# Narrow parameter rows and rotary table, spread over the partitions by TensorE

## The diff under test

Two narrow tables replace the wide ones: 2 rows of three parameter vectors plus a 2 x 128 selector, and 32 rows of cos and sin plus a 32 x 128 selector. ScalarE's queue loads both at the start. TensorE multiplies the selector with each table (jobs RW, three of 512 columns, in place of the second warm-up; jobs CS, two of 512 columns, before UG), and ScalarE copies the results to where the wide tables were. The decay of k leaves the table and multiplies the scores by partition and head. VectorE forms these factors from the inverse squares ahead of the convolution. Core of the diff:

```diff
...
 CONSTS = [("ident", P), ("hmask", H), ("qdecay", T), ("causal", T), ("qmask", P), ("pick", NT), ("share", TOKS),
-          ("iota", NCAND)]
+          ("iota", NCAND), ("kdecay", WT * H)]
 PARAMS = [("g_mix", DC), ("g_ffn", DC), ("ln_g", CH), ("ln_b", CH), ("dwb", CH), ("dww", CH * TAPS), ("gn", H)]
 ROWP = [("bproj", HD), ("g_ffn", HD), ("g_fin", HD)]
+ROPE_COLS = 2 * SEQ + P
+ROW_COLS = 3 * HD + P
 
...
 Z_SLOTS = 8
-WARM = (4, 4)
+WARM = 4
 BATCHES = [range(g, g + 2) for g in range(0, TILES - 2, 2)] + [range(TILES - 2, TILES - 1), range(TILES - 1, TILES)]
...
 
-JOBS = [("XT", 2 * WT - 2), ("XT", 2 * WT - 1), ("Q", 0), ("RB", 0), ("UV", 0), ("UV", 1)]
-JOBS += [("XT", i) for i in range(2 * WT - 2)] + [("UG", 0), ("UG", 1), ("K", 0), ("K", 1), ("GR", 0), ("GR", 1)]
+JOBS = [("XT", 2 * WT - 2), ("XT", 2 * WT - 1), ("RW", 0), ("RW", 1), ("RW", 2), ("Q", 0), ("RB", 0), ("UV", 0), ("UV", 1)]
+JOBS += [("XT", i) for i in range(2 * WT - 2)] + [("CS", 0), ("CS", 1)] + [("UG", 0), ("UG", 1), ("K", 0), ("K", 1), ("GR", 0), ("GR", 1)]
 JOBS += [("GA", i) for i in range(4)] + [("SC", 0), ("SC", 1)] + [("G", i) for i in range(4)] + [("CM", 0), ("RO", 0)]
...
     top = [at_kb + 35]
+    thin_rows = at("thin_rows", [2, ROW_COLS], 56)
+    thin_rope = at("thin_rope", [HALF, ROPE_COLS], 36)
 
...
             load(i)
-        sp.dma_start(wide(cs[:, :, :]), rope).then_inc(rope_in, 16)
         for i in range(6, FIRST_LOAD["RO"] + 2):
             load(i)
-        sp.dma_start(rwp[:, :], rowp).then_inc(rowp_in, 16)
         for i in range(FIRST_LOAD["GB"], FIRST_LOAD["QT0"] + 2):
...
         pe.wait_ge(warm_in, 1)
-        warm(WARM[0])
+        warm(WARM)
 
...
         window(WT - 1)
-        warm(WARM[1])
+        pe.wait_ge(rowp_in, 16)
+        for i in range(3):
+            b = start(("RW", i))
+            end(pe.matmul(b, thin_rows[:, 3 * HD:], thin_rows[:, i * HD:(i + 1) * HD], start=True, stop=True))
         pe.wait_ge(xT_done, 2)
...
             window(tt)
+        pe.wait_ge(rope_in, 16)
+        for w in range(2):
+            b = start(("CS", w))
+            end(pe.matmul(b, thin_rope[:, 2 * SEQ:], thin_rope[:, w * SEQ:(w + 1) * SEQ], start=True, stop=True))
         columns("UG", 2, xT[:, :, SEQ - CW:], CW)
...
 
+        act.dma_start(thin_rows[:, :], rowp).then_inc(rowp_in, 16)
+        act.dma_start(thin_rope[:, :], rope).then_inc(rope_in, 16)
         squares(WT - 1)
...
         act.activation(rst3, r2[:, WT - 1:WT], ACT.Sqrt).then_inc(rt3_done, 1)
+        for i in range(3):
+            copy_out(("RW", i), rwp[:, i * HD:(i + 1) * HD]).then_inc(rw_done, 1)
+            free(("RW", i), rw_done, i + 1)
         for tt in range(WT - 1):
...
             squares(tt)
+        for w in range(2):
+            copy_out(("CS", w), cs[:, w, :]).then_inc(cs_done, 1)
+            free(("CS", w), cs_done, w + 1)
         act.wait_ge(ug_done, 1)
...
 
-        pool.wait_ge(rope_in, 16)
+        pool.wait_ge(cs_done, 2)
         for j in range(2):
...
         inverse_square(slice(0, WT - 1))
+
+        dve.wait_ge(cst_in, 16)
+        dve.wait_ge(r2_done, 2)
+        dve.tensor_tensor(rd[:, :, :], C("kdecay").rearrange("p (m h) -> p m h", h=H), bc(r2, 2, H), ALU.mult).then_inc(rd_done, 1)
+        dve.wait_ge(rd_done, 1)
+        dve.tensor_tensor(cmask[:, :, :], bc(rd[:, WT - 1, :], 2, T), bc(C("causal"), 1, H), ALU.mult).then_inc(cmask_done, 1)
 
...
 
-        dve.wait_ge(rope_in, 16)
+        dve.wait_ge(cs_done, 2)
         dve.wait_ge(qraw_done, 1)
...
 
-        dve.wait_ge(r2_done, 2)
+        dve.wait_ge(rd_done, 1)
+        dve.wait_ge(cmask_done, 1)
         for q in range(2):
...
                 scores = bank(("SC", q))[:, j * H * T:(j + 1) * H * T]
-                if mt < WT - 1:
-                    dve.tensor_scalar(scm[:, mt, :], scores, r2[:, mt:mt + 1], None, ALU.mult).then_inc(scm_done, 1)
-                else:
-                    dve.scalar_tensor_tensor(scm[:, mt, :].rearrange("p (h n) -> p h n", h=H), scores.rearrange("p (h n) -> p h n", h=H),
-                                             r2[:, mt:mt + 1], bc(C("causal"), 1, H), ALU.mult, ALU.mult).then_inc(scm_done, 1)
+                by_head = bc(rd[:, mt, :], 2, T) if mt < WT - 1 else cmask[:, :, :]
+                dve.tensor_tensor(scm[:, mt, :].rearrange("p (h n) -> p h n", h=H), scores.rearrange("p (h n) -> p h n", h=H),
+                                  by_head, ALU.mult).then_inc(scm_done, 1)
             free(("SC", q), scm_done, 2 * q + 2)
...
         "ident": np.eye(P), "hmask": (p[:, None] // HALF == np.arange(H)[None, :]),
-        "qdecay": decays(2 * np.arange(T)) / 8.0, "causal": (p[:, None] <= np.arange(T)[None, :] + P - T),
+        "qdecay": decays(np.arange(T)) / 8.0, "causal": (p[:, None] <= np.arange(T)[None, :] + P - T),
         "qmask": (p[:, None] // T == p[None, :] // T) & (p[:, None] % T // NT == r_share[None, :]),
...
         "iota": np.tile(np.arange(NCAND), (P, 1)),
+        "kdecay": decays(SEQ - T - np.arange(SEQ))[::HALF].reshape(H, WT, P).transpose(2, 1, 0).reshape(P, -1),
     }
...
     ang = (pos[:, None] * inv[None, :]).astype(np.float32).astype(np.float64)
-    return np.ascontiguousarray(np.stack([np.tile(f(ang).T, (H, 1)) * decays(SEQ - T - np.arange(SEQ)) for f in (np.cos, np.sin)], axis=1).reshape(P, -1).astype(np.float32))
+    copies = np.tile(np.eye(HALF), (1, H))
+    return np.ascontiguousarray(np.concatenate([np.cos(ang).T, np.sin(ang).T, copies], axis=1).astype(np.float32))
 
...
               a["ret_gn_g"][0].reshape(2, 2, P).transpose(2, 1, 0).reshape(P, -1)]
-    rowp = [halved(a["b_conv_proj"][0]), halved(a["rms_ffn_g"][0]), halved(a["rms_final_g"])]
+    halves_of = np.repeat(np.eye(2, dtype=np.float32), T, axis=1)
+    rowp = [v.reshape(2, HD) for v in (a["b_conv_proj"][0], a["rms_ffn_g"][0], a["rms_final_g"])] + [halves_of]
     shared = {
...
```

More of the change, by code:

```diff
@@ L253, in build @@
     small = more("small", [P, 48])
+    rd = more("rd", [P, WT, H])
+    cmask = more("cmask", [P, H, T])
     assert base + top[0] * KB <= nc.sbuf_usable_end, top[0]
@@ L310, in build @@
     idx_done, dot_done, weigh_done, rstf_done, fin_done, eps_done = (sem(n) for n in ("idx_done", "dot_done", "weigh_done", "rstf_done", "fin_done", "eps_done"))
+    rw_done, cs_done, rd_done, cmask_done = (sem(n) for n in ("rw_done", "cs_done", "rd_done", "cmask_done"))
     krot_done, sel_done, zero_done, pair_done = (sem(n) for n in ("krot_done", "sel_done", "zero_done", "pair_done"))
@@ L923, in _ @@
         free(("CV", 0), cvar_done, 1)
-        dve.wait_ge(rowp_in, 16)
+        dve.wait_ge(rw_done, 3)
         dve.wait_ge(gs_done, 1)
@@ L1203, in pairs @@
         return t.reshape(-1, 2, P, D).transpose(0, 2, 1, 3).reshape(-1, P, 2 * D)
-    def halved(v):
-        return np.repeat(v.reshape(2, 1, -1), T, axis=1).reshape(P, -1)
     w_in = a["w_in"][0]
```

## What the kernel has to compute

```python
h = rms_norm(x, rms_mix_g)
q, k, v, g_ret, u_val, u_gate, gate_a, gate_b = split(h @ w_in)
# retention, 4 heads of 64: rotary on q and k, causal scores times decay
q, k = rotary(q), rotary(k) * 64 ** -0.5        # cos/sin of position x frequency (32 of them)
o = sum over m <= n of gamma_h ** (n - m) * (q_n . k_m) * v_m   # gamma_h = 1 - 2 ** (-5 - h)
a = (silu(g_ret) * group_norm(o)) @ w_ret_proj
# convolution branch
c = u_val * sigmoid(u_gate)
c = silu(layer_norm(depthwise_conv31(c) + dw_b))
b = c @ w_conv_proj + b_conv_proj
x = x + (sigmoid(gate_a) * a + sigmoid(gate_b) * b) @ w_out
# experts: 8 heads x top 16 of 16384, rows of u and v gathered per token
hn = rms_norm(x, rms_ffn_g)
x = x + sum(gelu(hn . u[e]) * gate * v[e] for the 128 experts e of the token)
return rms_norm(x, rms_final_g)
```

## Where the time went without the edit

| | |
|---|---|
| Time, median of 3 runs | 339.29 us (338.5 to 344.24) |
| The profiled execution, its own span | 343.8 us (other cores from 336.6) |
| TensorE busy | 267.1 us, 78% |
| VectorE busy | 185.2 us, 54% |
| GpSimd busy | 73.9 us, 22% |
| ScalarE busy | 53.1 us, 15% |
| DMA | 108.09 MB, mean 314 GB/s |
| Parameter rows | 768 KB, landed 29.9 us after their issue |
| Rotary table | 512 KB, landed 27.1 us after its issue |
| Chain that ended last | DMA 45%, TensorE 30%, VectorE 17% |

### Its profile

How to read it: one execution, slowest core, us unless ns; L and a number is a source line. 1 busy time by engine, 2 the same in 40 slices (tenths; PEclk the granted TensorE clock), 3 DMA queues, 4 the chain that set the end, 5 groups by cost and what they waited for, 6 DMA issues and landing times.

```text
span 343.8 us, 4590 instructions; the slowest of 8 cores (336.6 to 343.8 us)
## 1 busy us (share of the span) xinstructions
PE 267.1 (78%) x1602; PEld 129.7 (38%) x1602; DVE 185.2 (54%) x718; ACT 53.1 (15%) x107; POOL 73.9 (22%) x95
## 2 busy tenths in 40 slices
PE   5998999799999876759695796677576566865764
PEld 4997544589446554113132231222111111211211
DVE  0233699491431484687556864797543343444351
ACT  3131013013420432030004000030000000000012
POOL 1000035000040044223222242324242224234000
PEclk9998999899999996587889787878988978689868
DMA  7999999999799999999999999999999999999950
GB/s 163 302 337 298 343 335 327 342 333 327 226 315 322 348 349 318 341 328 342 339 334 330 322 329 334 342 332 344 338 333 337 341 333 318 336 332 341 331 203 31
DMA packets 15862, 108.09 MB, mean 314 GB/s; under 512 B 1760, under 2 KB 2144, under 8 KB 3296
## 3 DMA queue, kind: packets, MB, share of 16 engines
q0 software_dynamic: 9360, 67.11, 57.8%
q1 hardware_dynamic: 6480, 40.69, 36.6%
HBM read 107.53 MB, written 0.26 MB: 314 GB/s over the span
## 4 chain that ended last, share of the span: by engine, by line
DMA 45%; PE 30%; DVE 17%; issue 2%; POOL 2%; SPq 2%; ACT 1%; DVEq 0%; ACTq 0%
DMA rows<-table,idx 39%; PE psum L619 7%; DVE cacc L873 6%; DMA wring<-weights 6%; PE psum L404 5%; DVE rows L1110 5%; PE psum L494 4%; PE psum L419 3%; PE psum L392 3%; PE psum L610 2%; POOL rows L785 2%; PE psum L483 2%; DVE picked L1048 1%; PE psum L516 1%; SPq L336 1%
## 5 line engine op out<-in xcount | busy, mean ns | idle before, releaser
L1110 DVE SCALAR_TENSOR_TENSOR rows<-rows,psum 128x1024 f32<-128x1024 f32 x64 | 78.1, 1221 | 67.5 <-DMA rows<-table,idx 62.6
L610 PE MATMUL psum<-hsplit,sel 64*128 64x512 f32 x256 | 53.8, 509 | 58.2 <-DVEq L809 58.1
L785 POOL DMA_INDIRECT rows<-table,idx x63 | 59.2, 940 | 154.7 <-PE psum L619 126.2
L619 PE MATMUL psum<-rows,wide_w 128*32 128x512 f32 x512 | 86.0, 804 | 0.0
L610 PEld LDWEIGHTS psum<-hsplit,sel 64*128 64x128 f32 x256 | 22.9, 218 | 106.6 <-DVEq L809 99.5
L735 ACT ACTIVATE ge<-dots 128x2 f32<-128x2 f32 (+1 forms) x33 | 6.7, 203 | 168.1 <-DVE rows L1110 167.9
L619 PEld LDWEIGHTS psum<-rows,wide_w 128*32 128x32 f32 x512 | 16.0, 129 | 43.3 <-issue 34.1
L873 DVE SCALAR_TENSOR_TENSOR cacc<-cpad,prm,cacc 128x64 f32<-128x64 f32 x120 | 30.2, 332 | 0.1
L392 PE MATMUL psum<-xT,wring 128*128 128x96 f32 (+1 forms) x160 | 20.0, 290 | 1.6 <-DMA wring<-weights 1.6
L392 PEld LDWEIGHTS psum<-xT,wring 128*128 128x128 f32 x160 | 20.0, 207 | 2.0 <-issue 1.8
L404 PE MATMUL psum<-wring,hT 128*64 128x512 f32 (+1 forms) x96 | 18.0, 524 | 0.0
(11 more groups left out here) (169 smaller groups left out, 221.6 us busy)
## 6 DMA issues: line engine op xcount, KB each, us to landing
wring<-weights SPq DMA_DIRECT2D x34, 1024.0 KB, 21.5
xr<-xw SPq DMA_DIRECT2D x4, 512.0 KB, 16.6
keyT<-keys SPq DMA_DIRECT2D x1, 1024.0 KB, 14.4
rows<-table,idx POOLq DMA_INDIRECT x63, 18.5
rwp<-rowp SPq DMA_DIRECT2D x1, 768.0 KB, 29.9
cs<-rope SPq DMA_DIRECT2D x1, 512.0 KB, 27.1
out<-x SPq DMA_DIRECT2D x1, 256.0 KB, 2.0
cst<-consts SPq DMA_DIRECT2D x1, 165.0 KB, 12.5
```

The costliest lines, as they stand in the source:

```text
L610: mm = pe.matmul(psum[:, BANK["BC", g][half], :], sel[tok, g % NT, :], hsplit[tok, part, :], start=(part == 0), stop=(part == 1))
L619: mm = pe.matmul(psum[q * 32:(q + 1) * 32, ACC, :], wide_w[:, g % Z_SLOTS, th, NT - 1 - n:NT - 1 - n + T // 2], rows[:, slot, 1, half * HD ...
L785: pool.indirect_dma_start(rows[:, g % G_SLOTS, :, :].rearrange("p a d -> p (a d)"), None, table, bass.IndirectOffsetOnAxis(idx[:, g // SNT ...
L1110: dve.scalar_tensor_tensor(u, u, 1.0, psum[:, b:b + 2, :].rearrange("p b d -> p (b d)"), ALU.mult, ALU.mult, accum_out=dots[:, g:g + 1]).t ...
```

## Forecast, written ahead of the run

Up to the expert rows a TensorE and VectorE chain was taken to set the end, the gather stage moving with it. Gate product +1.0 us and VectorE 0.3 us gave +1.3, 340.6; expected 340.5 us, between 337.5 and 344.

## On the chip

The kernel now needs 2.5% more time.

The changed kernel took 349.64 us (median of 4 runs, 348.95 to 350.73), the kernel before 340.34 us beside it: ratio 1.0249, 95% interval 1.0208 to 1.029, slower by about 8.5 us. The predicted range ended at 344.

The account below looks back on a forecast made before the run.

Parts of the forecast that it names:

- The start of the gate product, forecast 1 us later,: TensorE ahead of the convolution taps: passes, rotary work and idle time sum to +0.5 to +1.9 us, say +1.0.
- Two-row matmuls that do not bring TensorE up to speed, 6 us, 346.5: Strongest way to a slower end: Q and UV run on at the early pace; slower by over 2% given 0.05.
- The three passes at -0.9 to +1.7 us: TensorE, in place of the second warm-up's 3.62 us: 2.7 us at K's pace, 5.3 at the slow pace.
- The two rotary passes at 1.8 us: TensorE between the windows and the gate product: 4 x 0.44 = 1.8 us, against 1.6 us of idle time there.
- the idle time of 1.6 us: TensorE's idle time ahead of the gate product, 27.77 - 26.16 us, set against the rotary passes.
- VectorE's products at 0.3 us: Two small VectorE products ahead of the convolution taps, about 0.3 us, adding directly to the chain.
- The saved transfers bring nothing: Some 1.1 MB less, 3.4 us of DMA time, only widens the DMA dip between 80 and 90 us: term zero.

## Review

### Why the prediction was wrong

The main cause, with its number: the three passes that spread the parameter rows multiply 2 rows, they took the place of a warm-up of 128 rows, and behind them TensorE ran Q at 7.1 us instead of 3.8 and UV at about 9.2 instead of 7.3. With the same passes padded by zeros to 128 rows the kernel's ratio to the kernel before fell from 1.0249 to 1.012, that is 4.4 of the 8.5 us. The reverse holds too: the old kernel with nothing changed but its second warm-up on 2 rows slowed by 1.0115 (1.0087 to 1.0144) and showed the same Q and UV. In the changed kernel the granted clock reads 0.50 through all of Q on five of the eight cores.

Point by point:

- **The start of the gate product, forecast 1 us later,** is the step that failed. It moved by about 8.1 us (medians of the cores, 27.1 and 35.3). The sum had only the length of the passes in it and put the lengthening of Q and UV at nothing, which was 5.2 us. In medians, Q starts 2.8 us later, Q is 3.3 us longer, UV 1.9, the rotary passes add 1.9; the idle time ahead of the gate product absorbed a part.
- **Two-row matmuls that do not bring TensorE up to speed, 6 us, 346.5** had been named as the strongest way to a slower end, and given a small chance (0.05 for slower by over 2%). This was the way taken, to about 349. Its own size was near, 3.3 + 1.9 = 5.2 us. The error was to call it unlikely, and not to add to it the slow end of the three passes' range.
- **The three passes at -0.9 to +1.7 us** against the warm-up: the slow end was right on the slowest core. They took 5.48 us, against 3.62. Over the cores the warm-up had taken 1.9 to 3.6 us (median 3.1), so the typical price was 2.4 us, more than the forecast's 1.7. Seven cores took 5.1 to 5.5 us for the passes; one, which entered them at the fast pace, took 3.84, and lost that pace within them. Padded to 128 rows and behind a wait of 1.9 to 3.5 us they took 4.5 to 5.5.
- **The two rotary passes at 1.8 us** were right (1.98 us), but the idle time of 1.6 us that was to take them had already been used up by the delay of Q and UV. And 1.6 us was the slowest core's; the median of the cores was 0.8. On the slowest core the gate product, behind that wait, had taken 8.98 us with a mean granted clock of 0.81, and 7.3 to 7.6 us on the others.
- **VectorE's products at 0.3 us** were too small. With the decays moved alone and both tables wide, the kernel slowed by 1.0036 (1.0016 to 1.0056), 1.2 us (0.6 to 1.9). On the chain about 0.5 us stands between the gate and the taps; whether there is more is not settled.
- **The saved transfers bring nothing** held, and here it is argued from the trace: 1.14 MB fewer moved, and the DMA share between 80 and 100 us fell to 0.22 and 0.36. The engines had caught up before the experts' rows, as they had before the change (0.77 between 80 and 90 us). No run changed the transfers alone.

What is shown and what is argued: that the number of rows decides the pace is shown from both sides. Over all traces Q took 3.7 to 4.0 us on 37 of the 40 cores of five kernels with passes of 128 rows ahead of it, and 7.06 to 7.09 us on all 24 cores of three kernels with passes of 2 rows or none. On the three exceptions (5.6 to 6.4 us) TensorE had waited 1.5 to 2.1 us for weights behind a warm-up at the fast pace. When 2- and 32-row passes were put behind the transposes, after a fast Q and UV, the gate product that followed went from 7.3 to 9.7 us. That 2 rows alone take the pace away is seen on one core of the changed kernel, whose clock fell during the three passes, and with the passes moved behind the gate product, where it fell within the 2-row ones on three cores (mean clock 0.77 to 0.94 over them). Whether 32 rows help in it was not tried; two rotary passes behind transposes at the fast pace left the gate product at 7.38 us on all cores. The Trainium skill ("TensorE: Matmul & The Clock Gate", "What's actually happening") describes throttled as the default state of TensorE, released by activity. These runs agree, with the addition that passes on 2 rows did not release it: on the slowest core TensorE was busy with them from 9.8 us on, and the next 32 instructions still took 7.09 us. With the passes padded a ratio of 1.012 remains. It is put down, by the trace and not by runs of their own, to passes longer than the warm-up they replace (5.2 us against 3.1, medians), the rotary passes, the late narrow table in the padded kernel and VectorE's products; it was not split further.

### What to carry to other kernels

Spreading a narrow table by TensorE is not only its columns in time: here a run of matmuls on 2 rows neither brought TensorE to its fast pace nor kept it there, so price the instructions behind such passes at both paces, and do not replace a warm-up by them. Where such a pass must stand ahead of work that the end waits for, fill the contraction to 128 rows with zeros, and clear the tile early enough that the pass does not wait for it. And ask first whether the bytes saved are on a path: here the DMA engines ran dry later, before the stage that fills them, and 1.14 MB less brought nothing that shows.

### What the runs showed of the hardware

- Matmuls on 2 of 128 rows, without a gap, left TensorE at the pace that idling leaves: Q 7.06 to 7.09 us in both cases, 3.7 to 4.0 us behind 128 rows. Behind 128 rows that were zero but for two, the fast pace came; so did it behind a warm-up of zeros only.
- Few rows also took the fast pace away. On one core the granted clock fell while 2-row passes kept TensorE busy (0.73 over the passes, 0.50 in the Q behind them). 32-row passes of 1.98 us took up to 3.6 behind 2-row ones (1.9 at least), and K, 13.93 us, took 15.4 to 16.8 behind both.
- The granted clock read 0.50 in the slow Q on the cores where it had changed by then (five of eight in the changed kernel), and 1.00 on the others, with the same 7.09 us. Up to the first change on a core the duration of a repeated instruction was the only witness.
- A short wait can cost the fast pace, and need not. On a core of the old kernel that idled 1.51 us between its warm-up (1.89 us, fast) and Q, Q took 6.0 us at a mean clock of 0.60; behind 1.11 us of idle time it took 3.76, and in another kernel 3.76 behind 1.65 us and 6.41 behind 1.98.
- Behind a wait of 2.1 to 2.2 us for the rotated q the product of the scores took 5.4 us on six of seven cores of the old kernel; with no wait ahead of it, in the kernel with the passes behind the gate product, 3.72 us on all eight.
